# Stick-breaking attention in pairs of heads: row halves for the logits, column halves for the V products, three pair buffers

## What was changed

The unit becomes a **slot**: one query block with both heads. The list of slots is `SLOTS` (128 a sequence instead of 256 items).

- Logits: a piece is 512 columns of both heads, head 0 in the first bank of `lg` and head 1 in the second, so two matmuls in a row use the upper and the lower 64 rows of the array. The mask is two 64-column products per head with 64 rows (`trim`, `eye64`).
- ACT handles both heads of a piece with one instruction. The scan of DVE waits for all pieces of the slot, and then runs once per head.
- `PiX` has three buffers of a pair, `wb` two of a pair. `wT` lies in R2 and holds two **supers** of two query blocks with both heads.
- V products: two query blocks (a super) at once, 256 columns a matmul, heads alternating between the column halves. They run at every other slot, 3 slots behind the second block and 4 behind the first. They use one bank `pv` and wait for the gate of the super before.
- The gate is one instruction of 2x128 columns a super, after the scans of the slot, and is written over the V blocks that no later query block reads (R1). The merge stage reads its operand from there. `m1T3` and `pT3` change places with it.
- Projections: after the first or second piece of the slot, into two banks `pj` in turn, each waiting for the group two before. DVE takes them out between the two scans of a slot, ACT after the pieces of the slot.

Core of the diff (lines that only rename or move a buffer are left out):

```diff
-NPIX, NWB, NWT = 4, 4, 5
-LAG_PV = 6
-ITEMS = [(c, qb, hh) for c in range(NCH) for qb in range(NB) for hh in range(2)]
+NPIX = 3
+LAG_PV = 3
+SLOTS = [(c, qb) for c in range(NCH) for qb in range(NB)]
...
 def pieces_of(n):
-    return (item_len(n) + 1023) // 1024
+    return (slot_len(n) + 511) // 512
+
+
+def super_at(n):
+    m = n - LAG_PV
+    return m // 2 if m >= 1 and m % 2 == 1 and m < NSL else None
...
+        wT = [R2[:, i * 8192:(i + 1) * 8192].rearrange("p (h k q) -> p h k q", h=2, k=NB) for i in range(2)]
...
-        pv = [po[0], po[2]]
-        pj = po[3][:, :]
+        pv = po[0]
+        pj = [po[2][:, :], po[3][:, :]]
...
+                    for hh in range(2):
+                        e.wait_ge(s_sub, 2 * g + hh + 1)
+                        if g >= 4:
+                            e.wait_ge(s_pv, g // 2 - 1)
+                        e.dma_start(out=wT[(g // 2) % 2][:, hh, i:i + nblk, i * 128:(i + 1) * 128],
+                                    in_=wb[g % 2][:, hh, 0:nblk * 128], transpose=True).then_inc(s_wT[g % 4][hh], 16)
...
                         for p_ in range(pieces_of(n)):
                             if nqk >= 2:
                                 e.wait_ge(s_sig, nqk - 1)
                             t = lg[nqk % 2]
...
+                            for hh in range(2):
+                                hs = slice(hh * 64, (hh + 1) * 64)
+                                ins = e.matmul(out=t[:, hh * 512:hh * 512 + m], lhsT=qT[cb][hs, col0:col0 + 128],
+                                               rhs=kT[cb][hs, c0:c0 + m], start=True, stop=(p_ > 0))
+                            if p_ == 0:
+                                for a in range(2):
+                                    for hh in range(2):
+                                        hs = slice(hh * 64, (hh + 1) * 64)
+                                        ins = e.matmul(out=t[:, hh * 512 + a * 64:hh * 512 + (a + 1) * 64], lhsT=trim[hs, a, :],
+                                                       rhs=eye64[hs, :], start=False, stop=(a == 1))
                             ins.then_inc(s_qk, 1)
                             nqk += 1
...
+                            if p_ == min(1, pieces_of(n) - 1) and proj_at(n) is not None:
...
+                                if i >= 2:
+                                    bank_wait(e, (s, "qkz"[PROJ[(i - 2) % 12][0]], 1 + (i - 2) // 12, PROJ[(i - 2) % 12][1]))
+                                pe_gemm(e, (s, "qkz"[gi], pc, t4), pj[i % 2], wt, hT3, t4)
+                    if super_at(n) is not None:
...
+                        if gu >= 1:
+                            e.wait_ge(s_gate, gu)
+                        for i in range(2):
+                            for hh in range(2):
+                                wt_wait(e, 2 * gu + i, hh)
+                        for j in range(nkb - 1, -1, -1):
+                            nq = 256 if j else 128
+                            for hh in range(2):
+                                kw = {"tile_position": (0, 64)} if hh == 1 else {}
+                                ins = e.matmul(out=pv[hh * 64:(hh + 1) * 64, 0:nq],
+                                               lhsT=vrev3[:, qb + j, c * 128 + hh * 64: c * 128 + (hh + 1) * 64],
+                                               rhs=wT[gu % 2][:, hh, j, 0:nq],
+                                               start=(j == nkb - 1), stop=(j == 0), **kw)
...
                     if n >= NPIX:
-                        e.wait_ge(s_sub, g - NPIX + 1)
+                        e.wait_ge(s_sub, 2 * (g - NPIX) + 2)
...
                         e.wait_ge(s_sig, QK_END[g])
+                        for hh in range(2):
+                            e.tensor_tensor_scan(out=PiX[g % NPIX][:, hh, 1:L + 1], data0=PiX[g % NPIX][:, hh, 1:L + 1], data1=zb,
+                                                 initial=1.0, op0=ALU.mult, op1=ALU.max).then_inc(s_scan, 1)
+                            if hh == 0 and proj_at(n) is not None:
+                                c, gi, t4 = proj_at(n)
+                                dve_proj(c, gi, t4, pj[proj_no(c, gi, t4) % 2])
+                    if super_at(n) is not None:
...
+                        e.tensor_tensor(out=vrev3[:, qb:qb + 2, c * 128:(c + 1) * 128],
+                                        in0=pv[:, 0:256].rearrange("p (b t) -> p b t", b=2),
```

More of the change, by code:

```diff
@@ L54, in proj_at, with proj_no, slot_len @@
 def proj_at(n):
-    c, qb, hh = ITEMS[n]
-    if c + 1 < NCH and hh == 0 and 2 <= qb < 2 + len(PROJ):
+    c, qb = SLOTS[n]
+    if c + 1 < NCH and 2 <= qb < 2 + len(PROJ):
         return (c + 1,) + PROJ[qb - 2]
     return None
-def item_len(n):
-    return (NB - ITEMS[n][1]) * 128
+def proj_no(c, gi, t4):
+    return (c - 1) * len(PROJ) + PROJ.index((gi, t4))
+def slot_len(n):
+    return (NB - SLOTS[n][1]) * 128
 def pieces_of(n):
-    return (item_len(n) + 1023) // 1024
+    return (slot_len(n) + 511) // 512
+def super_at(n):
+    m = n - LAG_PV
+    return m // 2 if m >= 1 and m % 2 == 1 and m < NSL else None
 def tile_plan():
@@ L76, in tile_plan @@
             tiles.append(((s, "qkz"[gi], 0, t4), "AD"[gi > 0], 8 + gi))
-        for n in range(NI):
+        for n in range(NSL):
             if proj_at(n) is not None:
@@ L114 @@
 QK_END = []
-for n_ in range(NSEQ * NI):
-    QK_END.append((QK_END[-1] if QK_END else 0) + pieces_of(n_ % NI))
+for n_ in range(NSEQ * NSL):
+    QK_END.append((QK_END[-1] if QK_END else 0) + pieces_of(n_ % NSL))
 def build_program():
@@ L207, in build_program @@
         Wc = [uview(82048 + i * 2304, ND * 128, BF16) for i in range(NWC)]
-        ysum = R2[:, 2048:3072].bitcast(F32)
-        qsum = R2[:, 3072:4096].bitcast(F32)
-        sqt = [R2[:, i * 1024:(i + 1) * 1024].bitcast(F32) for i in range(2)]
+        ysum = R1[:, 2048:3072].bitcast(F32)
+        qsum = R1[:, 3072:4096].bitcast(F32)
+        sqt = [R1[:, i * 1024:(i + 1) * 1024].bitcast(F32) for i in range(2)]
         meanP = uview(65536, NTAU, F32)
@@ L258, in build_program @@
         s_sub = sem("s_sub")
-        s_wT = [sem("s_wT%d" % i) for i in range(NWT)]
+        s_wT = [[sem("s_wT%d_%d" % (i, h)) for h in range(2)] for i in range(4)]
         s_pv = sem("s_pv")
@@ L357, in sp_prog @@
                 barrier(e, bk + 2)
-                for n in range(NI):
-                    g = s * NI + n
-                    nblk = NB - ITEMS[n][1]
-                    e.wait_ge(s_sub, g + 1)
-                    if g >= NWT:
-                        e.wait_ge(s_pv, g - NWT + 1)
-                    e.dma_start(out=wT[g % NWT][:, 0:nblk * 128].rearrange("p (j q) -> p j q", j=nblk),
-                                in_=wb[g % NWB][:, 0:nblk * 128], transpose=True).then_inc(s_wT[g % NWT], 16)
+                for n in range(NSL):
+                    g = s * NSL + n
+                    nblk = NB - SLOTS[n][1]
+                    i = g % 2
+                    for hh in range(2):
[4 more added lines that the diff above has]
+                                    in_=wb[g % 2][:, hh, 0:nblk * 128], transpose=True).then_inc(s_wT[g % 4][hh], 16)
                 barrier(e, bk + 3)
@@ L590, in pe_prog @@
                             t = lg[nqk % 2]
[L591 to L603 removed]
+                            c0 = col0 + p_ * 512
@@ L631, in pe_prog @@
                         bank_wait(e, (s, "sy") + PAIRS[j - 3])
-                    pe_gemm(e, (s, "sy", c, t4), PP[(2 * j + 1) % 6], wy, gT3, t4)
+                    for kc in range(NCH):
+                        ins = e.matmul(out=PP[(2 * j + 1) % 6].rearrange("p (b t) -> p b t", b=4), lhsT=wy[:, kc, :],
+                                       rhs=vrev3[:, t4 * 4:(t4 + 1) * 4, kc * 128:(kc + 1) * 128],
+                                       start=(kc == 0), stop=(kc == NCH - 1))
+                    ins.then_inc(s_acc, 1)
                 barrier(e, bk + 4)
@@ L847, in dve_prog @@
             e.tensor_single_scalar(out=ident32, in_=io1, scalar=0.0, op=ALU.is_equal).then_inc(s_ident, 1)
-            e.tensor_scalar(out=negmask[:, :], in0=io1, scalar1=0.0, scalar2=-30000.0,
-                            op0=ALU.is_le, op1=ALU.mult).then_inc(s_mask, 1)
+            for h in range(2):
+                hs = slice(h * 64, (h + 1) * 64)
+                for a in range(2):
+                    e.tensor_scalar(out=trim[hs, a, :], in0=io1[hs, :], scalar1=64.0 * (a - h), scalar2=-30000.0,
+                                    op0=ALU.is_ge, op1=ALU.mult).then_inc(s_mask, 1)
+                e.tensor_single_scalar(out=eye64[hs, :], in_=io1[hs, 0:64], scalar=-64.0 * h, op=ALU.is_equal).then_inc(s_mask, 1)
             e.wait_ge(s_cwld, 16)
```

138 lines of the change are left out of this document (52 added, 86 removed).

## What the kernel has to compute

```python
D_MODEL = 1024; BATCH = 16; SEQ = 2048; Q_BLOCK = 128; SB_HEADS = 16; SB_HEAD_DIM = 64
def _stick_breaking_attention(q, k, v):
    # A[t,s] = sigmoid(l_ts) * prod_{s<j<t} (1 - sigmoid(l_tj)), l_ts = q_t.k_s / sqrt(Dh), s < t
    for start in range(0, seq, Q_BLOCK):
        end = start + Q_BLOCK
        logits = jnp.einsum('bqhd,bkhd->bhqk', qf[:, start:end], kf[:, :end])
        mask = s_idx < t_idx
        log_not_beta = jnp.where(mask, jax.nn.log_sigmoid(-logits), 0.0)
        later = lax.cumsum(log_not_beta, axis=3, reverse=True) - log_not_beta
        weights = jnp.where(mask, jnp.exp(jax.nn.log_sigmoid(logits) + later), 0.0)
        outs.append(jnp.einsum('bhqk,bkhd->bqhd', weights, vf[:, :end]))

def _hybrid_layer(x, ...):
    h = x @ w_in                       # q, k, v, z_sb, c_val, c_gate, z_cv, g_sb, g_cv
    o_sb = _stick_breaking_attention(q, k, v)
    y_sb = (o_sb * silu(z_sb)) @ w_sb_proj
    u = silu(layer_norm(causal_depthwise_conv(c_val * sigmoid(c_gate), conv_w, conv_b)))
    y_cv = (u * silu(z_cv)) @ w_cv_proj
    merged = sigmoid(g_sb) * y_sb + sigmoid(g_cv) * y_cv
    return layer_norm(ALPHA * x + merged @ w_out)
```

## Baseline

| | us |
|---|---|
| median of 3 runs, slowest core | 3244.15 (3241.03 to 3443.35) |
| profiled execution: span of the slowest core (core 6) | 3236.3 |
| profiled execution: spans of the eight cores | 3209.6 to 3236.3 |
| attention stage, sequence 1: first scan to last gate, core 6 | 222.45 to 918.18 |
| attention stage, sequence 2: first scan to last gate, core 6 | 1820.31 to 2518.72 |

### Its profile

The page is one execution under the profiler, slowest core; times in us unless marked ns, Lnnn a source line. Parts: engine busy times, 40 slices in busy tenths (PEclk is TensorE's granted clock), DMA queues, the critical chain, the costliest instruction groups (busy, mean ns, idle before and its releaser), DMA issues.

```text
span 3236.3 us, 48203 instructions; the slowest of 8 cores (3209.6 to 3236.3 us)
## 1 busy us (share of the span) xinstructions
PE 2529.9 (78%) x15076; PEld 1284.3 (40%) x15272; DVE 2261.8 (70%) x1979; ACT 1134.0 (35%) x1613; POOL 1814.8 (56%) x1069
## 2 busy tenths in 40 slices
PE   4588888888988995794517888889889889958843
PEld 3554444444433442341207444444445334423421
DVE  4439999999931786524972599999999128764178
ACT  2324444444411233312342344444444113342132
POOL 1427777777731477442552477777777115773436
PEclk9988998888679997897857888888885899979976
DMA  3337777775543423435242577666766433244252
GB/s 93 53 40 114 114 116 118 114 112 105 105 63 34 75 59 72 88 36 137 77 163 28 74 112 116 111 107 109 118 107 110 49 35 74 59 89 71 32 154 98
DMA packets 797976, 286.43 MB, mean 89 GB/s; under 512 B 759300, under 2 KB 779780, under 8 KB 797734
## 3 DMA queue, kind: packets, MB, share of 16 engines
q1 hardware_dynamic: 610534, 233.00, 34.0%
q0 software_dynamic: 187200, 50.34, 16.0%
HBM read 157.43 MB, written 33.55 MB: 59 GB/s over the span
## 4 chain that ended last, share of the span: by engine, by line
PE 50%; DVE 15%; DMA 12%; issue 11%; POOL 5%; ACT 4%; SPq 2%; POOLq 1%; DVEq 0%; ACTq 0%
PE lg L514 16%; PE po L514 13%; DVE U L937 7%; PE po L617 4%; PE lg L602 4%; POOL U L445 4%; DMA v_phases<-U 3%; ACT U L755 3%; PE lg L557 3%; DMA U<-w_out 2%; DMA U<-U 2%; PE lg L658 2%; PE po L658 2%; PE lg L597 2%; PE lg L599 1%
## 5 line engine op out<-in xcount | busy, mean ns | idle before, releaser
L937 DVE TENSOR_TENSOR_SCAN U<-U,po 128x1536 f32<-128x1536 f32 (+15 forms) x512 | 1221.7, 2408 | 47.1 <-ACT U L755 47.0
L445 POOL TENSOR_TENSOR U<-U 128x1536 bf16<-128x1536 f32 (+15 forms) x512 | 1022.4, 2000 | 364.7 <-DVE U L937 331.6
L755 ACT ACTIVATE U<-lg 128x1024 f32<-128x1024 f32 (+7 forms) x768 | 568.4, 775 | 553.3 <-PE lg L602 384.7
L514 PE MATMUL lg<-hT,ws 128*128 128x512 bf16 x2148 | 523.5, 398 | 139.4 <-ACT sg L805 59.5
L514 PE MATMUL po<-hT,ws 128*128 128x512 bf16 x1798 | 507.4, 428 | 71.5 <-DVE U L909 53.1
L617 PE MATMUL po<-U,R 128*64 128x128 bf16 x4352 | 390.0, 242 | 29.3 <-DMA U<-U 29.1
L514 PEld LDWEIGHTS lg<-hT,ws 128*128 128x128 bf16 x2176 | 219.1, 102 | 425.5 <-issue 194.9
L617 PEld LDWEIGHTS po<-U,R 128*64 128x64 bf16 x4352 | 298.6, 122 | 198.0 <-issue 190.4
L602 PE MATMUL lg<-U 64*128 64x384 bf16 (+3 forms) x1248 | 350.7, 386 | 0.6
L514 PEld LDWEIGHTS po<-hT,ws 128*128 128x128 bf16 x1920 | 190.8, 106 | 306.9 <-issue 146.4
L331 POOL DMA_DIRECT2D ws<-w_in x144 | 129.2, 902 | 290.9 <-PE lg L514 117.8
(11 more groups left out here) (124 smaller groups left out, 2922.1 us busy)
## 6 DMA issues: line engine op xcount, KB each, us to landing
ws<-w_in POOLq DMA_DIRECT2D x144, 256.0 KB, 5.9
U<-x SPq DMA_DIRECT2D x64, 512.0 KB, 4.6
y<-R SPq DMA_DIRECT2D x32, 512.0 KB, 2.6
U<-U SPq DMA_TRANSPOSE x512, 3.5
u_phases<-U SPq DMA_DIRECT2D x16, 512.0 KB, 2.6
U<-u_phases SPq DMA_DIRECT2D x64, 128.0 KB
v_phases<-U SPq DMA_DIRECT2D x64, 128.0 KB
U<-v_phases SPq DMA_DIRECT2D x16, 512.0 KB, 3.7
```

The source lines that it names most:

```text
L445: e.tensor_tensor(out=wb[g % NWB][:, 0:L], in0=PiX[g % NPIX][:, 0:L], in1=PiX[g % NPIX][:, 1:L + 1], op=ALU.subtract).then_inc(s_sub, 1)
L514: ins = e.matmul(out=acc, lhsT=wt[:, kc, :], rhs=rhs3[:, kc, t4 * 512:(t4 + 1) * 512], start=(kc == 0), stop=(kc == NCH - 1))
L755: e.activation(out=PiX[g % NPIX][:, 1 + p_ * 1024: 1 + p_ * 1024 + m], in_=lg[nqk % 2][:, 0:m], func=AF.Sigmoid, scale=-0.125).then_inc(s_ ...
L937: e.tensor_tensor_scan(out=PiX[ib][:, 1:L + 1], data0=PiX[ib][:, 1:L + 1], data1=zb, initial=1.0, op0=ALU.mult, op1=ALU.max).then_inc(s_sc ...
```

## A guess before measuring

DVE was taken to bound the attention stage, the only one changed. The terms -5 - 13 + 13 + 4 - 22 + 14 = -9 us, put on the median of 3244.15, gave 3235, range 3208 to 3285.

## On the chip

New time over old: 0.9957, so close to no change.

| | before | after | forecast |
|---|---|---|---|
| median of 6 runs each, us | 3243.36 (3241.03 to 3443.35) | 3226.75 (3223.21 to 3234.18) | 3235 |
| ratio | | 0.9957 [0.9939, 0.9975] | |
| profiled span, slowest core | 3236.3 | 3227.3 | 9 less |
| mean granted clock by core | 0.844 to 0.856 | 0.821 to 0.823 | lower |

The account below looks back on a forecast made before the run.

Parts of the forecast that it names:

- the z wait: DVE's wait for the z sigmoid of query block 13: all 14 turns lose their 0.89, -13 us.
- disturbed chunks: About half of 14 chunks, where PE's wait for the projection bank delays DVE: that loss goes, -22 us.
- gates: DVE's gates in the attention stage: two of 0.18 become one of 0.32, over 128 supers, -5 us.
- rest of DVE's own list: DVE's scans in the attention stage: same number and sizes, only paired, price 0.
- the turn of the chunk: First scan of block 0 waits behind four sigmoids instead of two: 3.1 instead of 2.15, +13 us over 14 turns.
- first scans: First scan of each sequence waits for four sigmoids instead of two: 2 x 1.94, +4 us.
- half clock, the rest: PE at half clock in blocks 7 to 13 falls short of DVE: 1.0 a chunk, +14 us.
- chunk 7 and tail: End of the attention stage: the last gate waits for the last transpose and product as now, no change.
- The halves do not overlap: Rival on PE's array: its columns stay what they were, +26 us, 3270; chance 0.12.
- Half clock through the projections: Rival in blocks 7 to 13: PE's shortage of work keeps the clock low, 4.3 a chunk, 3281; chance 0.12.
- PE becomes the bound: Rival in blocks 2 to 13: no overlap and half clock in part of them, 3335; chance 0.08.
- Most waits of DVE go: Rival in the attention stage: the third buffer also hides the turns, 3200; chance 0.05.

Follow-up runs that it names:

- the best experiment: Projections in blocks 1 to 12 and block 0 worked head by head, both against the changed kernel; ratio 0.9811 to the kernel before, span 3181.0 us.

## Review

### Why the prediction was right or wrong

The time is right within 9 us of the median. One step failed, the z wait; a gain that I had put at nothing made up for it, and of the disturbed chunks the size came true without the sign that was to show it. From the profiled executions, both sequences:

| term | forecast | measured |
|---|---|---|
| gates | -5 | -5 |
| rest of DVE's own list | 0 | -9 |
| the z wait | -13 | +6 |
| the turn of the chunk | +13 | +12 |
| first scans | +4 | +2.6 |
| disturbed chunks | -22 | -20 |
| half clock, the rest | +14 | +5 |
| chunk 7 and tail | 0 | -1.6 |
| sum | -9 | -10 |

**The z wait** is the step that failed. I wrote that the group "is done before DVE asks", and that all 14 turns lose their 0.89. Only chunk 6 of each sequence, the one without a weight load beside it, has no such wait; the other twelve have 10.46 and 9.70 us of it, 20.2 together, against 13.9 before (7.02 + 6.90). I had reckoned when the projection could start by its bank and by DVE's place for it, and had left out what stands ahead of it in PE's own list: V products that wait for four transposes at once, and those in turn shared the DMA engines with the weight load, which the prediction's price of 0 for transposes also left out. The prediction did name this queue, as evidence for a rival ("with logits and projections behind them") and at the gate of block 14, but gave it no price at block 13. Later V products and earlier projections each remove it and make the span 11 to 12 us shorter, longer turns included; that is shown twice, though the earlier projections took the weight loads with them.

**Half clock** was forecast as a loss of its own, and is in truth part of the same wait: the projection of 2.74 for 6 starts late and runs slowly. Beside z it leaves 4.9 us (3.96 for logits, 0.97 for V products, all at the end of the chunk). Together the two terms were forecast at +1 and cost +11. An estimate for chunk 1: its projection took from 388.88 to 392.44, 3.56 us, where that of chunk 6 took 1.89 at full clock, so 1.7 of the 2.38 would have gone with full clock alone, and all of it with a start 2.4 earlier. The two were not separated by a run: to keep PE at full clock it would need work of its own, and no PSUM bank is free for its output.

**The disturbed chunks** went as forecast in size: the 19.6 us of DVE's waits for logits and V products, and ahead of the casts of k, are gone from the middle of the chunks. The way there was not as I gave it. I had written that PE's wait of 3.68 for the bank goes; it is still there, up to 3.56, and the projection after it still runs at half clock in 3.57, but DVE does not feel it. The reason that I gave had two halves, the bank and PE's shorter work. The bank is needed: with its freedom taken back, PE as short of work as now, every chunk is disturbed. That the shorter work is needed too, to absorb what is left of the wait, is likely from the sum in the prediction (5.9 us for PE in block 6 against DVE's 6.2) and not shown.

**The turn** was right to 0.1 us: 3.0 in the mean (2.94 to 3.30), forecast 3.1. The first scans each became 1.2 to 1.4 later and not 2 x 0.97, so they cost 2.6. **The gate** was right: 0.40 to 0.42 for 256 columns, 0.32 until the next scan starts. The scans kept their 2404 ns mean; their total is 1208.8 and not 1222. **The rest of DVE's list** lost about 9 us that I had at nothing: a chunk without other waits takes 84.52 - 3.03 = 81.5 of DVE's own, before 85.57 - 2.15 - 0.89 = 82.5, and the gates explain 0.4 of that. From start to start, marked waits taken off, the 448 scans of the 14 chunks lost 7.2 us (2341 to 2325 ns each) and the 112 steps for k and z 2.0. Idle times too short to be marked were 1.9 us before and 0.3 after, so they are the smaller part of it. Why a scan advances 16 ns sooner stays open; no experiment was made on it.

**The signs.** I had named as a sign of being wrong a wait of DVE inside the blocks 2 to 12. There are two small ones at the gate of block 12, 0.71 in chunk 3 of sequence 1 and 0.26 in chunk 0 of sequence 2, from the same late V products as the z wait.

**The rivals.** "The halves do not overlap" falls: a pair of 256-column V matmuls advances by 2 x 1.67 / 28 = 0.12 at full clock. "Half clock through the projections" falls as a rival for the time: the clock did fall to 0.77, and DVE did not wait for it outside the end of the chunk. "PE becomes the bound" falls, with PE busy 388 of 609 us. "Most waits of DVE go" did not happen in this kernel, and is what the best experiment reached: 3181.

### What to carry to other kernels

When a step is said to be "done before it is asked for", walk the list of the engine that does it from the last thing that can block, not only its inputs and its buffer; here a wait for transposes stood ahead of work that did not need them, and moving that work, and the weight loads with it, one block forward gave 11 us. Count as well what else is on the DMA engines when a transfer is waited for. Pairing work into larger items makes the consumer's first wait as long as the whole item: keep the order inside the item so that its first half can be used, above all at the widest one (34 us here). And when an engine off the bound gets much faster, expect the time to change mostly by waits on banks, buffers and queues: PE lost 396 us of busy time, and the kernel 14.
